# Rounded weights first, their remainder last, in every slab product; an expert's transposes one slab later

### Which function is being tuned?

```python
for l in range(DEPTH):                                   # 2 layers
    pl = split_columns(h @ w_in[l])                      # input projection
    pc = split_columns(hc @ w_in[l])
    ...
    x = x + mod[2] * (jnp.concatenate([oa, ob, og], axis=-1) @ w_out[l])
    ...
    if l % 2 == 0:
        y = swiglu(h, ffn_w_gate[l // 2], ffn_w_up[l // 2], ffn_w_down[l // 2])
    else:
        y = moe_swiglu(h, moe_router[l // 2], moe_w_gate[l // 2], moe_w_up[l // 2], moe_w_down[l // 2])

def swiglu(h, w_gate, w_up, w_down):
    return (jax.nn.silu(h @ w_gate) * (h @ w_up)) @ w_down

def moe_swiglu(h, router, w_gate, w_up, w_down):         # 8 experts, 2 of them for a token, 1024 -> 2816 -> 1024
    ...
    for e in range(N_EXPERTS):
        out = out + gates[:, e:e + 1] * swiglu(t, w_gate[e], w_up[e], w_down[e])
```

### Which lines change?

Within a slab the eight (or, for half a column range of a down slab, four) products with `w_hi` come first and those with `w_lo` last, in the experts and in every other projection. TensorE waits for the rounded weights ahead of a slab, and for the remainder ahead of the first product that reads it. In groups 1 to 4 of an expert the transposes of the group before stand behind the second slab and no longer behind the first; in the last group they stay behind the first.

```diff
@@ -783,11 +783,14 @@
                     mm = nc.tensor.transpose(tmp[j % 2][:, c * P:(c + 1) * P], e_tok[:, j % 2, c * P:(c + 1) * P], ident)
                 mm.then_inc(*sig("e_hT_ps").did(j))

-            def products(q, bank, st_hi, st_lo, k0, nk, n0, first, last):
+            def products(q, bank, st_hi, st_lo, k0, nk, n0, first, last, lo_at=None):
                 for kk in range(nk):
-                    for st, wt in ((st_hi, w_hi), (st_hi, w_lo), (st_lo, w_hi)):
-                        mm = nc.tensor.matmul(bank[:, :], st[:, k0 + kk, :], e_moving(wt, q, kk, n0),
-                                              start=(first and kk == 0 and wt is w_hi and st is st_hi), stop=(last and kk == nk - 1 and st is st_lo))
+                    for st in (st_hi, st_lo):
+                        nc.tensor.matmul(bank[:, :], st[:, k0 + kk, :], e_moving(w_hi, q, kk, n0), start=(first and kk == 0 and st is st_hi), stop=False)
+                if lo_at:
+                    pe.wait_ge(*lo_at)
+                for kk in range(nk):
+                    mm = nc.tensor.matmul(bank[:, :], st_hi[:, k0 + kk, :], e_moving(w_lo, q, kk, n0), start=False, stop=(last and kk == nk - 1))
                 return mm


@@ -805,7 +808,7 @@
                 for q in range(UP_SLABS):
                     j, part = divmod(q, 4)
                     kh = part % 2
-                    pe.wait_ge(*e_split_at("e_lo", q, item))
+                    pe.wait_ge(*e_split_at("e_hi", q, item - 1))
                     if q == 0:

                         if p == 0:
@@ -814,21 +817,23 @@
                         pe.wait_ge(*sig("e_silu").turn(j - 1, item))
                     elif part == 2 and j:
                         pe.wait_ge(*sig("e_act").turn(j - 1, item))
-                    products(q, acc[part // 2], st_hi, st_lo, 4 * kh, 4, 0, kh == 0, kh == 1).then_inc(*sig("e_used").did(q))
+                    products(q, acc[part // 2], st_hi, st_lo, 4 * kh, 4, 0, kh == 0, kh == 1, e_split_at("e_lo", q, item)).then_inc(*sig("e_used").did(q))
                     if q == 3:
                         scatter(item, (0, 1), False)
                     elif q == UP_SLABS - 1:
                         scatter(item, (2, 3), False)
-                    elif part == 0 and j:
+                    elif part == 1 and j and j < LAST:
+                        hidden_transposes(j - 1, item)
+                    elif part == 0 and j == LAST:
                         hidden_transposes(j - 1, item)
                 for d in range(DOWN_SLABS):
                     q = UP_SLABS + d
-                    pe.wait_ge(*e_split_at("e_lo", q, item))
+                    pe.wait_ge(*e_split_at("e_hi", q, item - 1))
                     if d == 0:
                         pe.wait_ge(*sig("e_y_lo").turn(1, item))
                     pe.wait_ge(*sig("e_rest").turn(d // 2, item))
                     for n in range(2):
-                        mm = products(q, acc[2 + n], eT_hi, eT_lo, 2 * d, 2, n * 512, d == 0, d == DOWN_SLABS - 1)
+                        mm = products(q, acc[2 + n], eT_hi, eT_lo, 2 * d, 2, n * 512, d == 0, d == DOWN_SLABS - 1, None if n else e_split_at("e_lo", q, item))
                     mm.then_inc(*sig("e_used").did(q))
                     if d == 0:
                         hidden_transposes(LAST, item)
@@ -851,6 +856,17 @@
         def _(pe):
             bank_free = {}

+            def tile_products(bank, st_hi, st_lo, k0, nk, t, hi, lo, a, bb, first, last, lo_at):
+
+                for kk in range(nk):
+                    for st in (st_hi, st_lo):
+                        nc.tensor.matmul(bank[:, 0:bb - a], st[:, k0 + kk, t * P:(t + 1) * P], hi[:, kk, a:bb], start=(first and kk == 0 and st is st_hi), stop=False)
+                if lo_at:
+                    pe.wait_ge(*lo_at)
+                for kk in range(nk):
+                    mm = nc.tensor.matmul(bank[:, 0:bb - a], st_hi[:, k0 + kk, t * P:(t + 1) * P], lo[:, kk, a:bb], start=False, stop=(last and kk == nk - 1))
+                return mm
+
             def project(key, slab_keys, k_firsts, stat_hi, stat_lo, tiles, cols_of, free_signal, after_slab=lambda s: None, stationary=None):


...
-                        for kk in range(nk):
-                            k = k_firsts[s] + kk
-                            for st, wt in ((stat_hi, hi), (stat_hi, lo), (stat_lo, hi)):
-                                mm = nc.tensor.matmul(acc[t][:, 0:bb - a], st[:, k, t * P:(t + 1) * P], wt[:, kk, a:bb],
-                                                      start=(s == 0 and kk == 0 and st is stat_hi and wt is hi),
-                                                      stop=(last_s and kk == nk - 1 and st is stat_lo))
+                        mm = tile_products(acc[t], stat_hi, stat_lo, k_firsts[s], nk, t, hi, lo, a, bb, s == 0, last_s, lo_split.at(i) if t == tiles[0] else None)
...
```

More of the change, by code:

```diff
@@ L860, in project @@
                     hi, lo = view(w_hi, i, nk, w), view(w_lo, i, nk, w)
-                    pe.wait_ge(*lo_split.at(i))
+                    pe.wait_ge(*hi_split.at(i))
                     if stationary:
@@ L897, in project_pairs @@
                                 pe.wait_ge(*bank_free[t])
[L898 to L903, removed]
+                            mm = tile_products(acc[t], stat_hi, stat_lo, k_firsts[s], nk, t, hi, lo, 0, 512, s == 0, last_s, lo_split.at(i) if pair == 0 and t == tiles[0] else None)
                             if last_s:
@@ L1115, in _ @@
                     hi, lo = view(w_hi, i, 4, c1 - c0), view(w_lo, i, 4, c1 - c0)
-                    pe.wait_ge(*lo_split.at(i))
+                    pe.wait_ge(*hi_split.at(i))
                     if kh == 0:
                         pe.wait_ge(*bank_free[t])
[L1119 to L1122, removed]
+                    mm = tile_products(acc[t], hT_hi, hT_lo, 4 * kh, 4, t, hi, lo, a, bb, kh == 0, kh == 1, lo_split.at(i))
                     if kh:
```

### What did one profiled run look like?

One profiled execution on the slowest core, in us unless ns is written; L12 is line 12 of the kernel. 1 busy time (PEld: TensorE's weight loads), 2 busy tenths in 40 slices (PEclk: granted clock), 3 DMA queues, 4 the chain that ended last, 5 costly groups with the idle time before them and its releaser, 6 DMA issues.

```text
span 1920.1 us, 25661 instructions
## 1 busy us (share of the span) xinstructions
PE 1824.7 (95%) x9086; PEld 1465.5 (76%) x9086; DVE 1243.2 (65%) x1460; ACT 1004.4 (52%) x1171; POOL 97.1 (5%) x148
## 2 busy tenths in 40 slices
PE   5999999899999999998999889999999999999997
PEld 3888855687888888887756678888888888888886
DVE  2654456544333333653564578998898898989897
ACT  3633345533222222452335467777777777777775
POOL 0254000000000000023200000000000000000000
PEclk9999999999999999998998889999999999999999
DMA  8321156423223222232264459999999999999997
GB/s 303 125 74 47 56 197 223 152 66 106 93 88 110 67 88 92 92 116 66 80 198 154 155 193 376 358 364 330 361 363 369 324 360 367 363 327 363 360 365 261
DMA packets 213164, 410.28 MB, mean 214 GB/s; under 512 B 13761, under 2 KB 62017, under 8 KB 213057
## 3 DMA queue, kind: packets, MB, share of 16 engines
q1 hardware_dynamic: 213056, 408.76, 61.4%
HBM read 407.66 MB, written 1.05 MB: 213 GB/s over the span
## 4 chain that ended last, share of the span: by engine, by line
PE 82%; DVE 7%; issue 5%; ACT 4%; DMA 1%; POOL 1%; ACTq 0%; SPq 0%; DVEq 0%; PEldq 0%
PE acc L789 32%; PE acc L874 18%; PE acc L1121 10%; PE acc L901 2%; PE tmp L923 2%; PE acc L935 2%; PE tmp L1069 2%; PE acc L1240 2%; DVE w_lo L1954 1%; PE acc L999 1%; PE acc L923 1%; PE acc L1021 1%; ACT w_hi L421 1%; PE tmp L783 1%; PE tmp L1100 1%
## 5 line engine op out<-in xcount | busy, mean ns | idle before, releaser
L1954 DVE TENSOR_TENSOR w_lo<-e_raw,w_hi 128x2048 fp32r<-128x2048 f32 (+1 forms) x288 | 601.9, 2111 | 74.4 <-ACT w_hi L1461 74.0
L1461 ACT ACTIVATE w_hi<-e_raw 128x2048 fp32r<-128x2048 f32 (+1 forms) x288 | 508.2, 1773 | 167.6 <-PE acc L789 167.4
L789 PE MATMUL acc<-w_hi,hg_hi 128*128 128x512 f32 x704 | 281.5, 400 | 7.0 <-DVE w_lo L1954 4.5
L789 PE MATMUL acc<-w_hi,hg_lo 128*128 128x512 f32 x704 | 275.9, 392 | 0.0
L789 PE MATMUL acc<-w_lo,hg_hi 128*128 128x512 f32 x704 | 275.2, 391 | 0.0
L424 DVE TENSOR_TENSOR w_lo<-raw,w_hi 128x2048 fp32r<-128x2048 f32 (+2 forms) x68 | 152.8, 2263 | 134.4 <-ACT w_hi L421 133.2
L421 ACT ACTIVATE w_hi<-raw 128x2048 fp32r<-128x2048 f32 (+2 forms) x68 | 125.5, 1868 | 82.2 <-PE acc L874 62.5
L789 PEld LDWEIGHTS acc<-w_hi,hg_hi 128*128 128x128 f32 x704 | 132.9, 189 | 40.0 <-DVE w_lo L1954 7.9
L789 PEld LDWEIGHTS acc<-w_hi,hg_lo 128*128 128x128 f32 x704 | 132.8, 189 | 28.7
L789 PEld LDWEIGHTS acc<-w_lo,hg_hi 128*128 128x128 f32 x704 | 133.1, 189 | 26.1
L874 PE MATMUL acc<-w_hi,hT_hi 128*128 128x512 f32 x368 | 144.8, 393 | 6.5 <-DVE hT_lo L2418 6.5
(11 more groups left out here) (344 smaller groups left out, 2924.2 us busy)
## 6 DMA issues: line engine op xcount, KB each, us to landing
e_raw<-moe_w_gate SPq DMA_DIRECT2D x183, 512.0 KB, 5.9
e_raw<-moe_w_up SPq DMA_DIRECT2D x180, 512.0 KB, 6.1
e_raw<-moe_w_down SPq DMA_DIRECT2D x176, 512.0 KB, 6.1
raw<-w_mod SPq DMA_DIRECT2D x96, 512.0 KB, 4.9
raw<-w_in SPq DMA_DIRECT2D x44, 512.0 KB, 4.6
raw<-ffn_w_gate SPq DMA_DIRECT2D x22, 512.0 KB, 4.0
raw<-ffn_w_up SPq DMA_DIRECT2D x22, 512.0 KB, 5.1
raw<-ffn_w_down SPq DMA_DIRECT2D x20, 512.0 KB, 5.0
```

What stands on the lines that cost most here:

```text
L789: mm = nc.tensor.matmul(bank[:, :], st[:, k0 + kk, :], e_moving(wt, q, kk, n0), start=(first and kk == 0 and wt is w_hi and st is st_hi), ...
L1461: ins = nc.scalar.activation(hi, src, ACT.Copy)
L1954: ins = tt(lo, src, hi.bitcast(F32), ALU.subtract)
```

### What were the times without the change?

| what | value |
|---|---|
| median of 3 runs | 1922.48 us (1920.61 to 1923.13) |
| profiled execution | 1921.86 us, span 1920.1 us |
| TensorE busy | 1824.7 us (95%), 9086 matmuls |
| VectorE, ScalarE busy | 1243.2 us (65%), 1004.4 us (52%) |
| 1400 to 1700 us (experts) | TensorE busy 298.16 us, VectorE 269.94 us, ScalarE 220.26 us, 356 GB/s |
| mean granted TensorE clock | 0.977 |

### What was expected?

TensorE was taken as the limit, with only its waits for remainders to win: experts 7 us, input projection 1.8, paired projection 1.8, together 10 to 11 us, transposes costing nothing. Predicted 1912 us, range 1905 to 1921 us.

### Faster or slower?

The kernel needs nearly the same time, 0.47% less.

The changed kernel takes 1911.85 us (median of 6 runs, 1910.36 to 1914.42) where the kernel before takes 1921.51 us on the same chip. The ratio is 0.9953, with a 95% interval of 0.994 to 0.9966: 9.7 us less, faster by more than 0.2%.

The account below looks back on a forecast made before the run.

Parts of the forecast that it names:

- Only waiting could be won: Whole kernel: no product or weight load is added or removed, so only TensorE's waits for remainders, 12.5 us together, can go.
- The experts' term, 7 us: Expert products: twelve waits for the remainder shrink, saving some 5 us by rows 1, up to 9 by rows 2.
- the weight loads' rows: Rows 2, expert stage: the twelve waits seen from weight loads, 10.8 us in all, the longest 3.3 us.
- The projections' term, 3.6 us: Input and paired projections: 1.8 us saved in each from their single waits for the remainder.
- a wait of over 1.8 us loses 1.8 us: Any slab: the remainder is needed only after eight products, 1.8 us later, so a longer wait loses about that.
- The 4.5 us wait: Input projection: TensorE's one wait for a weights' remainder, 4.5 us, predicted to lose 1.8 us.
- TensorE is the limit there: Where the change acts: TensorE sets the time, so less waiting for remainders, 12.5 us in all, shortens the kernel.
- The 2.2 us wait: Paired projection: TensorE's one wait for a weights' remainder, 2.2 us, predicted to lose 1.8 us.
- That the transposes cost nothing: Experts: transposes moved one slab later cost nothing; the opposing case, 32 stalls of 0.5 us, loses 16 us, giving 1928 us.
- a delay of about 1.3 us: Experts: later transposes start the next slab's rounding about 1.3 us later, with 5.4 us before it is wanted.

### Why was the prediction right in its time, and wrong in two terms?

**The time and its direction held.** Forecast were 1912 us and a gain of 10 to 11 us; measured were 1911.85 us and 9.7 us (ratio 0.9953, interval 0.994 to 0.9966). The main cause is that TensorE no longer waits for an expert slab's remainder before it starts on the slab. With the new order and the split wait in the experts alone, transposes and projections as before, the kernel took 1912.25 us against 1921.19 us, which is the whole gain. With the new order everywhere but the wait still ahead of the slab it took 1920.73 us, which is nothing.

**Only waiting could be won: right for the work, not for the clock.** The prediction said that no work is removed and only waits for the remainder can go. The number of matmuls is the same, 9086, and the order of the products by itself changed nothing. But 3.0 us of the gain are products that ran at full clock and not at half.

**The experts' term, 7 us, was too small; it measured 10.5 us.** It was to hold the short waits, which go altogether, and the one long wait of 2.9 us, which was to lose about 1.8 us. The short ones are in the seven later experts, and these took 7.1 us less, by the starts of their first and last products (687.0 to 679.9 us). That part was sized well by the weight loads' rows (7.5 us), and not by the matmuls' (2.9 us). In the down slabs only four products stand ahead of the remainder, 0.9 us and not 1.8, but the waits there were 0.3 us and went all the same. The step that failed is the long wait, in the first expert. There the late starts of slabs fell from 3.2 to 2.9 us only, as the remainders of the next slabs then came late too: VectorE worked without a pause, in turn 2.3 us for a remainder and 1.3 us for other tiles, so the remainders began 3.4 us apart where TensorE needs 2.7 us for a slab. And what was missing is the clock: behind the long wait two slabs took 3.0 us more than at full clock (1.8 us in the trace with only the order changed), and behind the four short ones none did. So the first expert took 3.3 us less (100.9 to 97.6 us), nearly all of it clock. The Trainium skill, "TensorE: Matmul & The Clock Gate", section "What's actually happening", says that TensorE has two clock rates, 1.2 and 2.4 GHz, and that how busy it has been recently selects between them; the trace agrees, with a granted clock of 0.85, 0.50, 0.51 and 1.00 in four stretches of 3 us from the wait on.

**The matmul's idle time understates what a wait costs.** The prediction weighed two rows for the same waits in the experts, 5.8 us at the matmuls and 10.8 us at the weight loads, and went between them. A matmul is shown as 0.39 us long, while the next one starts 0.23 us after it, so up to 0.16 us of each wait hides in a busy bar. In the kernel before, at the fourth slab of an expert:

```profile
1422.72 0.39 PE L789 MATMUL acc<-w_hi,hg_lo 128*128 128x512 f32 x1
1423.37 0.50 PE L789 MATMUL acc<-w_hi,hg_hi 128*128 128x512 f32 x1 [0.26 <-DVE w_lo L1954]
1423.70 0.40 PE L789 MATMUL acc<-w_lo,hg_hi 128*128 128x512 f32 x1
1423.94 0.39 PE L789 MATMUL acc<-w_hi,hg_lo 128*128 128x512 f32 x1
```

The idle time reads 0.26 us, but the starts lie 0.65 us apart (0.42 too much), and the next ones 0.33 us (0.10 too much).

**The projections' term, 3.6 us, was too large.** With the projections changed alone the kernel took 1920.33 us against 1921.19 us, ratio 0.9993 (0.9984 to 1.0003): 0.9 us, which can't be told from none. Two steps failed. The first is "a wait of over 1.8 us loses 1.8 us". The 4.5 us wait stands in front of products with 256 columns, not 512, so the eight with rounded weights fill only about 1 us before the remainder is wanted, and 1.5 + 1.8 us of the wait stayed: 1.2 us saved. The second is that TensorE is the limit there. The 2.2 us wait did shrink to 0.3 us, but TensorE then waited 2.7 us and not 0.9 us for a row that VectorE prepares for the router, so 1.8 of the 1.9 us came back. What the other wait gave, 1.0 us by the starts, was lost again at a later wait, around which the clock was at half for longer. In the trace with the projections changed alone, the lead over the kernel before was 2.3 us where the first changed wait begins and 2.1 us at the first expert product, so 3.0 us less waiting gave nothing there. That the clock would take its share each time is not shown; one trace of each kernel has this place.

**That the transposes cost nothing held, with the new waits only.** The whole change took 1911.85 us; with the transposes and the projections as before it took 1912.25 us, and the experts alone took 777.5 us with the transposes moved and 778.5 us without. Moved in the kernel before they cost 5.6 us (1926.79 us, ratio 1.0027, interval 1.0015 to 1.0038), since ScalarE then waits 1.2 us for them and the late remainder is wanted at once. The prediction had called a delay of about 1.3 us, and that the remainder would have 1.8 us more to come; with the remainder wanted that much later the delay no longer shows.

So that the time was met this closely is luck: a term too small by 3.5 us and one too large by some 3 us nearly cancelled.

### What carries over to other kernels?

Where a product is a sum of parts whose operands are made ready one after the other, order the sum by readiness and put each wait in front of the first part that reads its operand. Here that was worth 9 us of 1921, with no work removed, and it made the schedule tolerant of a producer that is 1.2 us late. Read what such waits cost from the starts of the instructions, and look at the granted clock behind the longest one. Then look at what is waited for next: 1.85 us taken off a wait were waited again at a row that another engine had not ready any sooner.

### What did the runs show of the hardware that I had not expected?

- A wait of 2.9 us on TensorE was followed by half clock in all four traces that have it (0.50 to 0.55 in the 3 us behind it). It held for 6 us in the kernel before, and for less in the kernel with only the order changed (0.55, then 0.89 in the next 3 us), whose first expert was 1.2 us quicker to its down products. With four waits of 0.2 to 0.6 us in its place the clock stayed full in both traces that have it so.
- A wait of 2.5 us at about 435 us was followed by a slower clock in four of six traces, with the same transposes behind it. The sixteen of them took 1.97 us at full clock and 2.8 to 3.1 us otherwise.
- At half clock the products of 512 columns start 0.43 us apart, at full clock 0.227 us. The Trainium skill, "TensorE: Matmul & The Clock Gate", section "Wait — 56ns, not 53.3ns?", has 426.7 ns and 215.7 ns for this size; the trace agrees at half clock, and at full clock these products, with weights loaded for each, are 11 ns slower.
